# Two fast feed-forward blocks: another order ahead of the rows, in the gating and at the end, and the pair sums moved from VectorE to GpSimd

**Trace summary.** The page is one execution under the profiler, slowest core; times in us unless marked ns, Lnnn a source line. Parts: engine busy times, 40 slices in busy tenths (PEclk is TensorE's granted clock), DMA queues, the critical chain, the costliest instruction groups (busy, mean ns, idle before and its releaser), DMA issues.

```text
span 2189.2 us, 33509 instructions
## 1 busy us (share of the span) xinstructions
PE 2142.4 (98%) x12698; PEld 1837.3 (84%) x12698; DVE 1449.8 (66%) x2344; ACT 1090.7 (50%) x1708; POOL 328.0 (15%) x275
## 2 busy tenths in 40 slices
PE   9999999999999999999999999999999999999998
PEld 6788887788999978877889999778778878888887
DVE  6766667469999843555589998466676655555522
ACT  5445554355465534565445555355565544444312
POOL 0221212220000030003300000300111053222211
PEclk9999999999999999999999999999999999999999
DMA  4311111142223322201322323421221232222221
GB/s 141 116 59 39 59 39 39 59 125 87 97 97 116 116 96 78 94 22 41 114 91 102 112 102 110 150 92 55 73 73 39 75 113 96 96 96 96 96 96 58
DMA packets 32827, 189.20 MB, mean 86 GB/s; under 512 B 3232, under 2 KB 7840, under 8 KB 12464
## 3 DMA queue, kind: packets, MB, share of 16 engines
q1 hardware_dynamic: 29520, 175.48, 22.9%
q0 software_dynamic: 3168, 11.80, 2.3%
HBM read 183.04 MB, written 7.37 MB: 87 GB/s over the span
## 4 chain that ended last, share of the span: by engine, by line
PE 82%; DVE 10%; ACT 4%; issue 2%; DMA 0%; SPq 0%; DVEq 0%; POOL 0%; ACTq 0%; POOLq 0%
PE ps L2385 22%; PE ps L2387 22%; PE ps L2386 21%; PE ps L2713 2%; DVE wl L1520 2%; PE ps L3204 1%; PE ps L3147 1%; PE ps L3187 1%; PE ps L2707 1%; ACT wh L541 1%; PE ps L3214 1%; PE ps L2979 1%; PE ps L3019 1%; PE ps L2737 1%; ACT wh L641 0%
## 5 line engine op out<-in xcount | busy, mean ns | idle before, releaser
L2385 PE MATMUL ps<-xh,wh 128*128 128x512 f32 (+1 forms) x1616 | 610.7, 378 | 9.8 <-DVE act_up L1410 6.4
L2387 PE MATMUL ps<-xh,wl 128*128 128x512 f32 (+1 forms) x1616 | 584.8, 362 | 0.0
L2386 PE MATMUL ps<-xl,wh 128*128 128x512 f32 (+1 forms) x1616 | 583.4, 361 | 0.0
L2385 PEld LDWEIGHTS ps<-xh,wh 128*128 128x128 f32 x1616 | 306.6, 190 | 59.5 <-issue 11.6
L2387 PEld LDWEIGHTS ps<-xh,wl 128*128 128x128 f32 x1616 | 305.7, 189 | 47.9
L2386 PEld LDWEIGHTS ps<-xl,wh 128*128 128x128 f32 x1616 | 306.6, 190 | 42.5 <-issue 4.3
L1254 DVE TENSOR_TENSOR wl<-raw,wh 128x2048 fp32r<-128x2048 f32 x84 | 194.6, 2317 | 168.4 <-ACT wh L541 168.3
L541 ACT ACTIVATE wh<-raw 128x2048 fp32r<-128x2048 f32 x84 | 160.6, 1911 | 159.2 <-PE ps L2387 159.1
L2385 PE MATMUL ps<-part_h,wh 128*128 128x256 f32 (+1 forms) x672 | 221.2, 329 | 2.0 <-DVE hT L1621 1.6
L2387 PE MATMUL ps<-part_h,wl 128*128 128x256 f32 (+1 forms) x672 | 220.5, 328 | 0.0
L2386 PE MATMUL ps<-part_l,wh 128*128 128x256 f32 (+1 forms) x672 | 219.8, 327 | 0.0
(11 more groups left out here) (431 smaller groups left out, 4143.4 us busy)
## 6 DMA issues: line engine op xcount, KB each, us to landing
raw<-in_stream SPq DMA_DIRECT2D x158, 1024.0 KB, 4.8
wl<-in_stream POOLq DMA_DIRECT2D x8, 512.0 KB, 6.1
hankd<-tabd SPq DMA_DIRECT2D x1, 3072.0 KB, 16.7
hank<-hankd POOLq DMA_DIRECT2D x4, 768.0 KB, 5.3
hT<-in_xT SPq DMA_DIRECT2D x4, 512.0 KB, 6.6
keepd<-hT POOLq DMA_DIRECT2D x1, 2048.0 KB, 9.7
hT<-keepd POOLq DMA_DIRECT2D x8, 256.0 KB, 4.9
out<-hT SPq DMA_DIRECT2D x8, 256.0 KB, 2.5
```

What stands on the lines that cost most here:

```text
L2385: pe.matmul(out, w_hi, a_hi, start=start, stop=False, skip_group_check=goes_on)
L2386: pe.matmul(out, w_hi, a_lo, start=False, stop=False, skip_group_check=goes_on)
L2387: return pe.matmul(out, w_lo, a_hi, start=False, stop=stop, skip_group_check=goes_on)
```

**Timings so far.**

| what | us |
| --- | --- |
| median of three runs | 2192.49 |
| profiled execution | 2191.11 |
| its span | 2189.2 |
| TensorE busy | 2142.4 (98%) |
| VectorE busy | 1449.8 (66%) |
| ScalarE busy | 1090.7 (50%) |
| GpSimd busy | 328.0 (15%) |
| one of the four pair sums, 128x256, on VectorE (median) | 0.42 |

**Reference program.**

```python
def swiglu(x, w_gu, w_down):
    g, u = jnp.split(x @ w_gu, 2, axis=-1)
    return (jax.nn.silu(g) * u) @ w_down

h = h + swiglu(rms_norm(h, ffn_norm[layer]), ffn_w_gu[layer], ffn_w_down[layer])
```

**Patch.** On VectorE, the scaling of a plain unit and its product become two functions (`scale_out`, `gate`), with the tokens' rests, a half of the next weights and, for units 4 and 5, weight sums put between them. On ScalarE the first `copy_out` and the fifth rounding stand ahead of unit 5's SiLU. The product of a gate unit is split: the left half one place earlier, and it alone counts as taking the result from PSUM. The second chunk pair's sums fall due later (place 11 in place of 5). The four sums of each pair are made on GpSimd, in a loop over the pairs after its weight transfers. At the end the final additions, splits and lows are in another order.

```diff
@@ -158,9 +158,9 @@
 DONE_AT = [ORDER.index((j, 6)) for j in range(len(STREAM))]
 DONE = running(lambda j, k: k != 6)
 FORKS = running(lambda j, k: STREAM[j][0] == "gate" and k in (0, 2, 4))
-JOINS = running(lambda j, k: STREAM[j][0] == "gate" and k in (1, 3, 5))
+JOINS = running(lambda j, k: STREAM[j][0] == "gate" and k in (1, 3, 5, 6))
 ADDS = running(lambda j, k: STREAM[j][0] == "down")
-PAIR_SUMS_AT = {1: 1, 5: 2, DONE_AT[DOWN_AT[3]] + 1: 4}
+PAIR_SUMS_AT = {1: 1, 11: 2, DONE_AT[DOWN_AT[3]] + 1: 4}
 PAIR_SUMS_AT.update({DONE_AT[GATE_AT[2 * m + 1]] + 4: m for m in (3, 5, 6, 7)})
 HIDDEN_AT = {DONE_AT[DOWN_AT[7]] + 1: REST, DONE_AT[DOWN_AT[7]] + 2: REST + 1}
 HIDDEN_AT.update({DONE_AT[GATE_AT[n]] + 4: n for n in range(REST + 2, FC)})
@@ -479,9 +479,7 @@
             kind, n = STREAM[j]
             if kind == "down":
                 return half_added, fast_count(half_added, f, ADDS[j, k])
-            if k == 6:
-                return prod_made, FC * f + n + 1
-            return join_made(f, j, k) if k == 3 else fork_made(f, j, k)
+            return join_made(f, j, k) if k in (3, 6) else fork_made(f, j, k)
 
         block = ctx.enter_context(nc.Block())
 
@@ -700,7 +698,7 @@
                 def products():
                     for p in range(len(ORDER) + 4):
                         j, k = ORDER[p - 1] if 0 < p <= len(ORDER) else (None, None)
-                        if j in GATES and k in (0, 2, 4):
+                        if j in GATES and k in (0, 2, 4) and p > 1:
                             copy_out(j, k)
                         j, k = ORDER[p - 2] if 1 < p <= len(ORDER) + 1 else (None, None)
                         if j in GATES and k == 5:
@@ -726,8 +724,9 @@
                 gate_up(4)
                 for p in ORDER[:LEAD]:
                     hi(*p)
+                copy_out(0, 0)
+                hi(*ORDER[LEAD])
                 gate_up(5)
-                hi(*ORDER[LEAD])
                 products()
                 for i in range(3):
                     split_hi(u0 + 31 + i)
@@ -1390,46 +1389,34 @@
                     dve.wait_ge(hi_made, u + 1)
                     dve.tensor_tensor(wl[:, u % 2, left], raw[:, u % 2, left], wh[:, u % 2, left].bitcast(F32), ALU.subtract).then_inc(lo_made, 1)
 
-                def gate_up(n):
+                def scale_out(n):
                     dve.wait_ge(units_used, u0 + n + 1)
+                    if n:
+                        dve.wait_ge(prod_made, FC * f + n)
                     b = 2 * (n % 2)
                     dve.tensor_tensor(scaled[:, :, :], ps[:, b:b + 2, :], rstd[:, :].unsqueeze(1).to_broadcast([P, 2, SEQ]), ALU.mult).then_inc(gu_made, 1)
-                    if n < PLAIN - 2:
-                        split_lo_half(n + 2)
+
+                def gate(n):
                     dve.wait_ge(silu_made, FC * f + n + 1)
                     dve.wait_ge(gu_made, gu_count(f, n))
                     dve.tensor_tensor(act_of(n), act_of(n), scaled[:, 1, :], ALU.mult).then_inc(prod_made, 1)
 
-                def gated(j):
+                def gated_left(j):
                     n = STREAM[j][1]
                     dve.wait_ge(silu_made, FC * f + n + 1)
                     dve.wait_ge(*piece_done(f, j, 6))
-                    dve.wait_ge(*join_made(f, j, 3))
-                    left, right = act_of(n)[:, 0:TOK], act_of(n)[:, TOK:]
-                    dve.tensor_tensor(left, left, result_of(j, 6), ALU.mult)
+                    left = act_of(n)[:, 0:TOK]
+                    dve.tensor_tensor(left, left, result_of(j, 6), ALU.mult).then_inc(joined, 1)
+
+                def gated_right(j):
+                    n = STREAM[j][1]
+                    dve.wait_ge(*join_made(f, j, 6))
+                    right = act_of(n)[:, TOK:]
                     dve.tensor_tensor(right, right, scaled[:, 1, TOK:], ALU.mult).then_inc(prod_made, 1)
 
                 def hidden_lo(n):
                     dve.wait_ge(hid_hi_made, FC * f + n + 1)
                     dve.tensor_tensor(part_l[:, n - REST, :], act_of(n), part_h[:, n - REST, :].bitcast(F32), ALU.subtract).then_inc(hid_lo_made, 1)
-
-                def pair_sums(m):
...
 
                 def pair_lo(m):
                     i = m % 4
@@ -1573,11 +1560,12 @@
                             up_right(j)
                         elif k == 5:
                             gate_right(j)
+                        j, k = ORDER[p - 2] if 1 < p <= len(ORDER) + 1 else (None, None)
+                        if j in GATES and k == 6:
+                            gated_left(j)
                         j, k = ORDER[p - 3] if 2 < p <= len(ORDER) + 2 else (None, None)
                         if j in GATES and k == 6:
-                            gated(j)
-                        if p in PAIR_SUMS_AT:
-                            pair_sums(PAIR_SUMS_AT[p])
+                            gated_right(j)
                         if p - 2 in PAIR_SUMS_AT:
                             pair_lo(PAIR_SUMS_AT[p - 2])
                         if p - 3 in PAIR_SUMS_AT:
@@ -1588,40 +1576,59 @@
                 split_lo(u0 + 1)
                 dve.wait_ge(rstd_made, STATS[name] + 1)
                 for n in range(4):
-                    gate_up(n)
+                    scale_out(n)
                     if n:
                         token_rests(n - 1)
+                    split_lo_half(n + 2)
+                    gate(n)
                     tokens(n)
                     token_sums(n)
-                pair_sums(0)
                 token_rests(3)
                 pair_lo(0)
                 pair_sums_lo(0)
-                gate_up(4)
+                scale_out(4)
                 first_sum(0)
                 second_sum(0)
+                gate(4)
                 for q in ORDER[:LEAD]:
                     lo(*q)
                 difference(0)
-                gate_up(5)
+                scale_out(5)
                 last_sum(0)
+                gate(5)
                 products()
-                for i in range(3):
-                    split_lo(u0 + 31 + i)
-                    for c in ends_in(FC - REST, i - 1):
-                        dve.wait_ge(resid_added, 8 * RESID[name] + c + 1)
-                        low_of_scaled(to, to_gain, c)
-                    for c in ends_in(FC - REST, i):
-                        if c < KC - 1:
-                            dve.wait_ge(chunk_done, 7 * f + c + 1)
-                        else:
-                            dve.wait_ge(units_used, u0 + 33)
-                        if c == 0:
-                            dve.wait_ge(half_added, fast_count(half_added, f, ADDS[last_piece]))
-                        dve.tensor_tensor(hT[:, c, :], hT[:, c, :], ps[:, 6 + c % 2, :], ALU.add).then_inc(resid_added, 1)
-                for c in ends_in(FC - REST, 2):
+                def add_rest(c):
+                    if c < KC - 1:
+                        dve.wait_ge(chunk_done, 7 * f + c + 1)
+                    else:
+                        dve.wait_ge(units_used, u0 + 33)
+                    if c == 0:
+                        dve.wait_ge(half_added, fast_count(half_added, f, ADDS[last_piece]))
+                    dve.tensor_tensor(hT[:, c, :], hT[:, c, :], ps[:, 6 + c % 2, :], ALU.add).then_inc(resid_added, 1)
+
+                def next_low(c):
                     dve.wait_ge(resid_added, 8 * RESID[name] + c + 1)
                     low_of_scaled(to, to_gain, c)
+
+                split_lo(u0 + 31)
+                add_rest(0)
+                add_rest(1)
+                add_rest(2)
+                split_lo(u0 + 32)
+                next_low(0)
+                add_rest(3)
+                next_low(1)
+                add_rest(4)
+                next_low(2)
+                add_rest(5)
+                split_lo(u0 + 33)
+                next_low(3)
+                next_low(4)
+                add_rest(6)
+                next_low(5)
+                add_rest(7)
+                next_low(6)
+                next_low(7)
 
             dve.memset(sel[:, :, :, :].bitcast(F32), 0.0).then_inc(ba_rows, 1)
             for k in range(4):
@@ -2260,6 +2267,24 @@
             for p in range(HEADS):
                 period(p)
             
+            def pair_sums(f, m):
+                pool.wait_ge(prod_made, FC * f + 2 * m + 2)
+                if m:
+                    pool.wait_ge(hid_hi_made, FC * f + 2 * m)
+                    pool.wait_ge(hid_lo_made, FC * f + 2 * m)
+                else:
+                    pool.wait_ge(operand_hi, fast_count(operand_hi, f, 11))
+                    pool.wait_ge(operand_lo, fast_count(operand_lo, f, 11))
+                    pool.wait_ge(tokens_summed, fast_count(tokens_summed, f, 16))
+                a, b, n = act_of(2 * m), act_of(2 * m + 1), 4 * m
+                b11, b12, b21, b22 = a[:, 0:TOK], a[:, TOK:], b[:, 0:TOK], b[:, TOK:]
+                pool.tensor_tensor(ssq[:, 0:TOK], b12, b11, ALU.subtract).then_inc(pair_summed, 1)
```

(10 more changed lines are left out.)

**Outcome.** About level: a run takes 0.33% more time than it did.

The kernel after took 2199.01 us (median of ten runs, 2198.16 to 2200.18), the kernel before 2192.14 us on the same occasions (median of ten). The ratio is 1.0033, with a 95% interval of 1.0024 to 1.0042: slower by 0.33%, where 2176 us was forecast.

What follows compares the result with a forecast made beforehand. TensorE was taken to set the time in the gating stage, VectorE close behind. Head stops 6.5, gated products 5, clock 4.5 and final additions 0.5 us sum to 16.5 us, giving 2176 us, range 2169 to 2185.

Steps and rivals of the forecast that it cites:

- four sums in a row take about 2.6 to 3 us ... most of this should be covered: Pair sums on GpSimd, in place of 1.55 us; ScalarE waits, but its weight pieces run four or more places ahead.
- takes four sums per pair (about 1.55 us) out of VectorE's queue: Gating stage: relieving VectorE, with the earlier bank release, wins 5 of 6.4 us of waits for gated products.
- The terms for the order: Both gating stages: gains counted for the head stops 6.5 us, gated products 5, clock 4.5, earlier final additions perhaps 0.5.
- The copy put ahead of the SiLU: Head of each gating stage: first partial-result copy no longer waits behind the SiLU, winning 6.5 of 7.2 us.
- The waits for gated products: Gated units: left half alone releases the bank one place earlier and VectorE loses four sums per pair; 5 of 6.4 us.
- the clock 4.5 us was counted: After the head stops in both blocks: of about 5 us lost to a lower granted clock, 4.5 us comes back.
- The strongest way to the other side: Gating stage: slower sums hold ScalarE, 16 pairs cost TensorE about 1.3 us more each, 2197 us; slower by over 0.2% 0.04.

**Why the prediction was wrong: the sums cost 15.7 us, where their cost was counted as covered.**

**Main cause.** The change joins two things that work against each other. With the new order and the sums of each pair left on VectorE the kernel took 2183.3 us, 8.7 us (0.41%) less than before; putting the sums on GpSimd adds 15.7 us to that and gives the measured 2199.0, where 2176 was forecast. With the old order and only the sums moved it took 2216.0 us, 24 us more than before. So the slowdown is the sums on GpSimd, and not the order. The way from the sums to TensorE can be followed in the trace: they come late, ScalarE stands still for the last of them, and TensorE then stops eight times, 11.2 us in all, for a copy that stands behind them in ScalarE's queue. With the sums on VectorE the copies stop it for 1.1 us in all, and the clock (the share below full clock times the length of each window where it fell) costs 1.8 us in place of 5.3.

**The step that failed first: "four sums in a row take about 2.6 to 3 us ... most of this should be covered".** They took 4.6 us (542.71 to 547.32). The price was read from operations that ran elsewhere in the program, and halved, to 0.65 to 0.75 us a sum. That is right for GpSimd alone: the first pair's first sum, with no operation of VectorE beside it, took 0.74 us, the shortest of its line (ns, shortest/median/longest of the 16 first sums in the kernel after):

```profile
L2281 POOL TENSOR_TENSOR ssq<-act_up x16: 742/1137/1627, 499.0 to 1282.8; 128x256 f32<-128x256 f32 x16
```

Beside VectorE's operations on two SBUF tensors a sum took 1.1 to 1.2 us. And this was not covered: ScalarE's queue is in a fixed order, and all four roundings of a pair wait for the last sum (the first two of them read the gated chunks and not the sums), with the copy behind them. ScalarE stood up to 3.7 us there, 12.9 us in the first block. With the roundings and lows three places later the copies stopped TensorE for 1.4 us, and the kernel took 2192.1 us, 6.9 us less, though the shift brought 5.8 us of new waits for those lows. An estimate from these numbers, which no run shows: four sums of 0.74 us take 3.0 us, so the longest holds would be about 1.6 us shorter, and of the stops of 2.05, 1.62, 1.61 and 0.33 us about 0.5 us would be left in each block. By it the covering nearly holds at the counted price, and fails at the real one.

**The second: "takes four sums per pair (about 1.55 us) out of VectorE's queue".** They went out of its queue, and VectorE was no freer. While GpSimd runs beside it, 4.6 us per pair, an operation of VectorE on two SBUF tensors takes up to 1.24 us in place of 0.68. Around 545 us four such operations, which start the next one every 0.60 us when GpSimd is idle, took 1.16 + 1.16 + 0.81 + 1.16 us to the next start or, for the last, by that spacing: about 1.9 us lost, more than the 1.55 us saved. The busy time of VectorE says the same: in the new order 1456.1 us with the sums moved and 1455.7 with the sums its own, though it then runs 64 operations more. Four subtractions per pair on GpSimd whose result nobody used, with the sums on VectorE, made the kernel 21.4 us slower. The Trainium skill, "Perfetto Trace Analysis", section "Optimizing Scalar/DVE Operations", warns that the two engines share an SBUF read port, so that moving work between them might not help; the 0.68 and 1.24 us of this trace agree. The Trainium skill, "SBUF — State Buffer", section "Who interferes with whom", says that a VectorE instruction with at most one SBUF input, outside its two-port modes, does not contend with GpSimd; the 0.41 us of the joins that read PSUM, beside GpSimd or not, agree.

How the 15.7 us divide between the late sums and VectorE's slower operations is in part open. In the kernel with the sums moved TensorE's waits for VectorE's joins and products are no longer than with the sums on VectorE (6.5 us against 7.7), so the slower operations of VectorE do not show in them. But with the hold taken away 8.8 of the 15.7 us remained, and no run parts the slower operations from the lows that this shift itself made late.

**The terms for the order.** The copy put ahead of the SiLU took the 3.6 us stop at the head of each block away (0.56 us is left), as counted. The waits for gated products fell from 6.4 to 1.7 us, 4.7 where 5 was counted; with the sums on VectorE they are 1.5 us, so the new order did this, which releases the bank earlier, and the move of the sums added nothing. For the clock 4.5 us was counted; with the sums on VectorE 3.5 us of the 5.3 came back, with the sums on GpSimd none. But 16.5 us was the wrong size for the whole: with the sums on VectorE the gain is 8.7. The step that failed here is the assumption that a stop taken away leaves none. VectorE is busy 211.6 of 219 us in that kernel, and a new wait of TensorE, for a join in VectorE's full queue, cost 6.2 us.

**The strongest way to the other side** was named almost as it came: slower sums that hold ScalarE, 1.3 us per pair, 2197 us. Measured are 15.7 / 16 = 0.98 us per pair and 2199.0 us. That the total comes so near is luck in part: the price per pair was too high, and the 2176 us that it was added to were 7 us too low. What was wrong was its chance, 4%: the price that would have decided it, that of the two engines side by side, was not among the rows it went by.

**What to carry to other kernels.**

Before work is moved from VectorE to GpSimd, look at what VectorE's operations beside it read: here those with an operand in PSUM kept their 0.41 us, those with two SBUF tensors went from 0.68 to as much as 1.24 us, and the move gave VectorE back nothing. Price an operation from rows in which the same neighbours run, and look at what stands behind the consumer in its fixed queue: here four roundings that together take 1.9 us stood still for up to 3.7 us, and behind them a copy that TensorE needed. When a change joins a reordering and a move, try each alone; one was worth 8.7 us and the other cost 15.7.

**What was not expected of the hardware.**

GpSimd and VectorE took turns instruction by instruction: side by side each started every 1.15 us (VectorE 543.16, 544.32; GpSimd 542.71, 543.81, 544.97), where VectorE starts a 128x512 subtraction of two SBUF tensors every 0.60 us while GpSimd is idle, and neither was shut out for the length of the other's four operations. The Trainium skill, "SBUF — State Buffer", section "Who interferes with whom", calls the shared port pair an exclusive lock, and says that a VectorE instruction with two SBUF inputs contends with a GpSimd instruction that reads SBUF; the starts by turns agree, though no run here shows how the lock passes. And the loss of clock moved with the stops: before, the granted clock was 0.85 of full speed (a mean of its levels of 1.2 and 2.4 GHz) over the 9 us that held the 3.6 us stop; after, these 9 us show 1.00, and 530 to 560 us, with a new stop of 2.05 us in them, show 0.94. A stop alone does not settle it: with the sums on VectorE TensorE stopped 1.96 us in each block for a join of VectorE, and the clock was 0.83 over 9 us around the first and 1.00 over 20 us around the second.
